# A hybrid decoder layer on eight cores: four convolution taps in one half of the rows and three in the other are computed by ScalarE and GpSimd instead of TensorE

### Which function is being tuned?

```python
h = rms_norm(x, norm_pre_w, 1e-6)
proj = h @ w_in                                   # 2048 -> 11264
q, k, v, z_a, u_glu, z_c, ga, gc = jnp.split(proj, split_points, axis=-1)
...                                               # differential attention -> y_attn
u = u_glu + b_glu
u = u[..., :1024] * jax.nn.sigmoid(u[..., 1024:])          # GLU
u = causal_depthwise_conv(u, w_dw, b_dw)          # 31 taps per channel, 1024 channels
u = layer_norm(u, ln_g, ln_b, 1e-5)               # over the 1024 channels
u = jax.nn.silu(u) * jax.nn.silu(z_c)
y_conv = u @ w_pw2 + b_pw2
m = jax.nn.sigmoid(ga) * y_attn + jax.nn.sigmoid(gc) * y_conv
x = x + rms_norm(m @ w_out, norm_post_w, 1e-6)
```

### Which lines change?

In half 0, VectorE keeps its three taps and four more leave TensorE; in half 1 three leave it. For each of these taps ScalarE multiplies the shifted `uT` by the tap's weight per channel into a buffer `tm` (four buffers in half 0, two in half 1), and GpSimd adds that buffer to `yT` in place. TensorE has six sets of products in half 0 and seven in half 1. The square of a unit and its sums come two `tap` units after its own instead of one, and everything that read the finished `yT` waits for GpSimd's last addition (`ptap`).

```diff
--- before.py
+++ after.py
@@ -34,7 +34,7 @@
...
-          "factor_a": ("Rq", "Rxq"), "conv_a": ("yT", "ysq"), "tap_v": ("tap",), "stat_a": ("mu", "v2"), "end_a": ("gsq", "groot"),
+          "factor_a": ("Rq", "Rxq"), "conv_a": ("yT", "ysq"), "tap_v": ("tap",), "tap_p": ("ptap",), "tap_a": ("tm",), "stat_a": ("mu", "v2"), "end_a": ("gsq", "groot"),
...
@@ -111,6 +111,7 @@
 CAST_A = (2, 4, 7, 9, 11)
 SQ_FREED = {2: 0, 3: 1, 4: 2, 5: 3, 8: 5, 9: 6, 10: 4, 11: 8}
 RAW = (2,)
+LATE = 2
 
 
 class Half:
@@ -132,7 +133,8 @@
             self.fg = ((0, 448), (448, 448))
             self.slots = ((0, 1), (1, 2), (3, 2), (5, 2))
             self.fill = ((('v', 1), ('z', 0)), (('z', 1), ('v', 2)), (('z', 2, 3), ('v', 3)), (('z', 4, 5, 6, 7),))
-        self.taps, self.nq = (3, 7) if half == 0 else (0, 8)
+        self.taps_v, self.taps_p, self.nq = (3, 4, 6) if half == 0 else (0, 3, 7)
+        self.taps = self.taps_v + self.taps_p
         self.nh = self.no + self.halo
         self.nu = self.no + 32
         self.nt = self.no // 128
@@ -261,13 +263,15 @@
     assert mx.at <= m.at
     cw = m.f32(CW_N)
     w4v = cw[:, 0:32 * H.nq].rearrange("p (c k) -> p c k", c=8)
-    wtap = cw[:, 224:248].rearrange("p (c k) -> p c k", c=8)
+    wtap = cw[:, 32 * H.nq:32 * H.nq + 8 * H.taps].rearrange("p (c k) -> p c k", c=8)
     lamv = cw[:, 256:512]
     Sx = m.f32(NX) if NX else None
     sq_at = m.at
     u4 = m.bf(4 * NU).rearrange("p (j n) -> p j n", j=4)
-    wdg = [m.bf(1024)[:, 0:128 * H.nq].rearrange("p (k n) -> p k n", k=4 * H.nq) for k in range(2)]
+    wdg = [m.bf(128 * H.nq).rearrange("p (k n) -> p k n", k=4 * H.nq) for k in range(2)]
     ysq = m.f32(FM)
+    if NX:
+        tm = [m.f32(FM) for k in range(2)]
     mq = Bump(r1, sq_at)
     xsq = [mq.f32(4 * n) for n in (XM, XM, XS)]
     m.at = max(m.at, mq.at)
@@ -280,6 +284,9 @@
     mz = Bump(r1, z_at)
     zat = [mz.f32(512) for k in range(2)]
     m.at = max(m.at, mz.at)
+    if not NX:
+        tm = [m.f32(FM) for k in range(4)]
+        assert m.at <= 2 * (34816 + 13824)
     Rx = Bump(r1, rx_at).f32(NX) if NX else None
 
     m = Bump(r1, sq_at)
@@ -528,7 +535,7 @@
             c = nc_[0]
             nc_[0] += 1
             add('conv', c)
-            taps.extend(range(c * NG, c * NG + NG))
+            taps.extend(range(c * NG, c * NG + NG + (LATE if c == 7 else 0)))
             if c + 1 < 8:
                 add('shift', c + 1)
                 add('wd', c + 1)
@@ -1266,7 +1273,7 @@
     def squared(m):
 
         cc, (c, n) = m // NG, H.fg[m % NG]
-        w.wait_ge(*(made('tap', m, H.taps - 1) if H.taps else made('yT', m)))
+        w.wait_ge(*made('ptap', m, H.taps_p - 1))
         if m > NG:
             w.wait_ge(*made('s2', m - 1))
         out = M.ysq[:, 0:n] if cc else M.s2[:, c:c + n]
@@ -1342,10 +1349,18 @@
                 eng.activation(out=M.yT[:, cc, c:c + n], in_=bank(4 + m % 2, n), func=AF.Identity, bias=M.bdw[:, cc:cc + 1]).then_inc(*done('yT', m))
         elif what == 'tap':
             m, = a
-            if m:
-                squared(m - 1)
-            if m == 8 * NG - 1:
-                squared(m)
+            if m == 0:
+                w.wait_ge(*made('cw'))
+            for t in range(H.taps_p):
+                if t == 2 and m >= LATE:
+                    squared(m - LATE)
+                if m < 8 * NG:
+                    cc, (c, n) = m // NG, H.fg[m % NG]
+                    at, shift, k = m * H.taps_p + t, c + 2 + H.taps_v + t, len(M.tm)
+                    if at >= k:
+                        w.wait_ge(*made('ptap', (at - k) // H.taps_p, (at - k) % H.taps_p))
+                    eng.activation(out=M.tm[at % k][:, 0:n], in_=M.uT[:, cc, shift:shift + n], func=AF.Copy,
+                                   scale=M.wtap[:, cc, H.taps_v + t:H.taps_v + t + 1]).then_inc(*done('tm', m, t))
         elif what == 'za':
             n, g, tiles = a
             w.wait_ge(*made('rcol', 'own'))
@@ -1468,7 +1483,7 @@
 
         cc, (c, n) = m // NG, H.fg[m % NG]
         y = M.yT[:, cc, c:c + n]
-        for t in range(1, 1 + H.taps):
+        for t in range(1, 1 + H.taps_v):
             w.wait_ge(*(made('tap', m, t - 2) if t > 1 else made('yT', m)))
             eng.scalar_tensor_tensor(out=y, in0=M.uT[:, cc, c + 1 + t:c + 1 + t + n], scalar=M.wtap[:, cc, t - 1:t], in1=y,
                                      op0=ALU.mult, op1=ALU.add).then_inc(*done('tap', m, t - 1))
@@ -1611,11 +1626,10 @@
                               in1=M.w4v[:, cc, :].unsqueeze(2).to_broadcast([128, 4 * H.nq, 32]), op=ALU.mult).then_inc(*done('wdg', cc))
         elif what == 'tap':
             m, = a
-            tapped(m)
-            if m > NG:
-                summed_up(m - 1)
-            if m == 8 * NG - 1:
-                summed_up(m)
+            if m < 8 * NG:
+                tapped(m)
+            if m >= NG + LATE:
+                summed_up(m - LATE)
         elif what == 'consts':
             w.wait_ge(*made('cf'))
             eng.tensor_scalar(out=M.sublnw, in0=M.sublnw, scalar1=1.0 - LAM_INIT, scalar2=None, op0=ALU.mult).then_inc(*done('subln'))
@@ -1642,7 +1656,7 @@
             eng.reciprocal(out=M.s2, in_=M.s2).then_inc(*done('v3'))
         elif what == 'ln':
             cc, = a
-            w.wait_ge(*(made('tap', cc * NG + NG - 1, H.taps - 1) if H.taps else made('yT', cc * NG + NG - 1)))
+            w.wait_ge(*made('ptap', cc * NG + NG - 1, H.taps_p - 1))
             w.wait_ge(*made('mu'))
             eng.tensor_tensor(out=M.yT[:, cc, :], in0=M.yT[:, cc, :], in1=M.s1, op=ALU.subtract).then_inc(*done('ln', cc, 0))
             w.wait_ge(*made('v3'))
@@ -1857,6 +1871,18 @@
                 w.wait_ge(*made('u2', 7))
                 w.wait_ge(*made('neglam'))
             eng.dma_start(out=M.wopb[pi % 2].rearrange("p w a n -> p (w a n)"), in_=io["wop"][pi]).then_inc(*landed('wop%d' % (pi % 2), pi))
+        elif what == 'tap':
+            m, = a
+            NG = len(H.fg)
+            if m < 8 * NG:
+                cc, (c, n) = m // NG, H.fg[m % NG]
+                y = M.yT[:, cc, c:c + n]
+                w.wait_ge(*(made('tap', m, H.taps_v - 1) if H.taps_v else made('yT', m)))
+                for t in range(H.taps_p):
+                    w.wait_ge(*made('tm', m, t))
+                    if t:
+                        w.wait_ge(*made('ptap', m, t - 1))
+                    eng.tensor_tensor(out=y, in0=y, in1=M.tm[(m * H.taps_p + t) % len(M.tm)][:, 0:n], op=ALU.add).then_inc(*done('ptap', m, t))
         elif what == 'zev':
             cc, g, b = a
             c0, n = H.fg[g]
@@ -2125,8 +2151,7 @@
     wpad = np.zeros((32, 1024), np.float32)
     wpad[1:] = inputs['w_dw'][0]
     cw[:, 0:32 * H.nq] = wpad.reshape(8, 4, 8, 4, 32)[8 - H.nq:].transpose(1, 4, 2, 3, 0).reshape(128, 32 * H.nq)
-    if H.taps:
-        cw[:, 224:248] = inputs['w_dw'][0][0:3].reshape(3, 8, 128).transpose(2, 1, 0).reshape(128, 24)
+    cw[:, 32 * H.nq:32 * H.nq + 8 * H.taps] = inputs['w_dw'][0][0:H.taps].reshape(H.taps, 8, 128).transpose(2, 1, 0).reshape(128, 8 * H.taps)
     lam = np.concatenate([inputs['lambda_q1'][0], inputs['lambda_k1'][0], inputs['lambda_q2'][0], inputs['lambda_k2'][0]])
     cw[:, 256:512] = lam[None, :]
     cb = np.zeros((128, CB_N), np.float32)
```

### Where does the old version spend its time?

One profiled execution on the slowest core, in us unless ns is written; L12 is line 12 of the kernel. 1 busy time (PEld: TensorE's weight loads), 2 busy tenths in 40 slices (PEclk: granted clock), 3 DMA queues, 4 the chain that ended last, 5 costly groups with the idle time before them and its releaser, 6 DMA issues.

```text
span 1100.8 us, 20808 instructions; the slowest of 8 cores (1090.5 to 1100.8 us)
## 1 busy us (share of the span) xinstructions
PE 1057.4 (96%) x7904; PEld 663.0 (60%) x7904; DVE 561.4 (51%) x1218; ACT 326.0 (30%) x519; POOL 123.2 (11%) x216
## 2 busy tenths in 40 slices
PE   3899999999999999999999999999999999999997
PEld 1455557886666677777665566666666666644443
DVE  4684676767557225677678433333333333315333
ACT  3652223331101056776674211111111111102111
POOL 0120100101011101111231011010101100000000
PEclk9999999999999999999999999999999999999999
DMA  8979676654666453330272261545717354064443
GB/s 199 277 101 207 116 148 129 120 101 88 132 126 126 84 118 62 70 74 23 49 129 40 39 116 21 96 56 98 134 24 151 59 94 78 1 192 172 153 153 137
DMA packets 50669, 118.07 MB, mean 107 GB/s; under 512 B 6657, under 2 KB 13057, under 8 KB 47234
## 3 DMA queue, kind: packets, MB, share of 16 engines
q0 software_dynamic: 27072, 62.93, 34.9%
q1 hardware_dynamic: 23490, 53.71, 16.0%
HBM read 162.95 MB, written 16.59 MB: 163 GB/s over the span
## 4 chain that ended last, share of the span: by engine, by line
PE 90%; DMA 3%; issue 2%; DVE 2%; ACT 1%; POOL 1%; SPq 0%; DVEq 0%; ACTq 0%; POOLq 0%
PE ps L1214 22%; PE ps L1035 11%; PE ps L1255 11%; PE ps L1075 7%; PE ps L1236 6%; PE ps L1142 6%; PE ps L1223 6%; PE ps L1107 5%; PE ps L1186 5%; PE ps L1175 3%; PE ps L1062 2%; PE ps L1092 2%; PE ps L1155 2%; DMA wring<-wp 1%; DMA zoz<-xf 1%
## 5 line engine op out<-in xcount | busy, mean ns | idle before, releaser
L1214 PE MATMUL ps<-hTo,wring 128*128 128x384 bf16 x1536 | 257.6, 326 | 0.0
L1214 PEld LDWEIGHTS ps<-hTo,wring 128*128 128x128 bf16 x1536 | 150.1, 98 | 98.9
L1851 POOL DMA_DIRECT2D wring<-wp x168 | 89.3, 546 | 627.2 <-PE ps L1214 235.5
L1428 ACT ACTIVATE zoz<-zoz 128x384 f32<-128x384 f32 x96 | 50.2, 525 | 308.4 <-DVE zoz L1787 308.4
L1035 PE MATMUL ps<-hTo,wring 128*128 128x384 bf16 x768 | 125.1, 326 | 0.0
L1787 DVE TENSOR_TENSOR zoz<-ps,R 128x384 f32<-128x384 f32 x96 | 53.4, 558 | 127.9 <-PE ps L1214 127.2
L1035 PEld LDWEIGHTS ps<-hTo,wring 128*128 128x128 bf16 x768 | 75.1, 98 | 49.8 <-issue 0.2
L1397 ACT ACTIVATE r<-ps 128x1024 bf16<-128x1024 f32 (+2 forms) x104 | 88.9, 910 | 30.2 <-PE ps L1155 30.0
L1075 PE MATMUL ps<-hTo,wring 128*128 128x384 bf16 x480 | 78.9, 326 | 0.5 <-DVE both L1592 0.5
L1790 DVE TENSOR_TENSOR zoz<-ps,zoz 128x384 f32<-128x384 f32 x48 | 26.7, 557 | 99.5 <-PE ps L1236 97.5
L1062 PE MATMUL ps<-hTo,wring 128*128 128x384 bf16 x288 | 51.6, 340 | 24.5 <-DMA wring<-wp 19.0
(11 more groups left out here) (142 smaller groups left out, 1176.4 us busy)
## 6 DMA issues: line engine op xcount, KB each, us to landing
wring<-wp POOLq DMA_DIRECT2D x168, 256.0 KB, 7.2
r<-usc SPq DMA_DIRECT2D x32, 295.2 KB, 6.2
hTo<-xr SPq DMA_DIRECT2D x9, 1024.0 KB, 6.4
r<-xf SPq DMA_DIRECT2D x10, 768.0 KB, 10.0
both<-wop POOLq DMA_DIRECT2D x4, 1024.0 KB, 16.0
zoz<-wop POOLq DMA_DIRECT2D x4, 1024.0 KB, 15.1
r<-wout POOLq DMA_DIRECT2D x4, 1024.0 KB, 20.9
wring<-wout POOLq DMA_DIRECT2D x4, 1024.0 KB, 11.9
```

The source lines that it names most:

```text
L1214: mm = eng.matmul(bank(b0 + k, n), lhsT=wv[:, dc, cs], rhs=M.hTo[:, dc, H.halo + c0:H.halo + c0 + n], start=(dc == 0), stop=(dc == 15))
L1851: eng.dma_start(out=M.wring[:, 4096 * slot + 1024 * c:4096 * slot + 1024 * (c + 1)], in_=io["wp"][k, :, 1024 * c:1024 * (c + 1)]).then_inc ...
```

### How long did it take before?

| | before |
|---|---|
| time, median of 3 runs | 1100.83 us (1099.3 to 1101.91) |
| profiled execution: time, span of the slowest core | 1102.39 us, 1100.8 us |
| cores 0, 2, 4, 6 (half 0) | 1096.8, 1100.8, 1095.6, 1096.5 us |
| cores 1, 3, 5, 7 (half 1) | 1094.4, 1094.1, 1090.5, 1092.2 us |
| granted TensorE clock, mean | 0.991 to 0.998 |
| busy, core 2: PE, DVE, ACT, POOL | 1057.4, 561.4, 326.0, 123.2 us |
| share of PE in the chain that ended last | 90% |
| PE line L1092 (the convolution) in that chain | 2% |

### What did the forecast say?

The prediction took TensorE to bound the kernel where the change acts, even cores setting the time: 4.0 us off for fewer products, 0.4 given back, 1100.8 - 3.6 = 1097.2 us, range 1094.0 to 1101.5.

### Did it help?

Change in run time: +4.1%.

| | before | after |
|---|---|---|
| time, median of 4 | 1101.01 us (1099.3 to 1101.91) | 1147.9 us (1141.55 to 1171.39) |
| ratio | | 1.0413, 95% interval 1.0386 to 1.0441 |
| profiled execution: time, span of the slowest core | 1102.39, 1100.8 us | 1141.55, 1139.9 us |
| cores 0, 2, 4, 6 (half 0) | 1096.8, 1100.8, 1095.6, 1096.5 us | 1139.9, 1131.2, 1130.4, 1129.6 us |
| cores 1, 3, 5, 7 (half 1) | 1094.4, 1094.1, 1090.5, 1092.2 us | 1137.7, 1115.7, 1113.4, 1118.6 us |

A forecast was written before the change was run, and what follows sets the result against it.

The forecast's parts named there:

- TensorE bounds the kernel there, and what it no longer does comes off the end.: Convolution block into next projection block: TensorE sets the time; 96 of 672 products fewer in half 0 save 4.0 us.
- VectorE's three taps stay, at 616 ns each.: Half 0's convolution units: VectorE keeps its three taps at an unchanged 616 ns each, with GpSimd's additions following them.
- GpSimd has 11.6 us of work in 19.3.: Half 0, each block of three units: GpSimd's additions at about 0.96 us make 11.6 us of work in 19.3 us.
- ScalarE 7.0 us more.: Half 0, each 19.3 us block: ScalarE's products at 0.58 us add 7.0 us beside about 5.2 us of other work.
- Nearly all stays hidden; give back 0.4 us.: Half 0: the added ScalarE and GpSimd work stays nearly all hidden; 0.4 us lost to an occasional late eviction or sigmoid.
- The way to slower: ScalarE, held by buffers that GpSimd frees, comes late to the two banks; 1 us in each block, 1104.8 us.: Convolution evictions: late ScalarE costs TensorE 1 us in each of eight blocks, 8 us against 4.0 saved; slower overall 0.14.
- Half 1 ends some 5 us earlier anyway.: Half 1's (odd) cores end some 5 us before the even cores, which set the time; its own saving is 3.1 us.

### Why was the prediction wrong?

The main cause: GpSimd's additions hold up VectorE. In half 0 GpSimd made 96 additions of 384 columns, 1.15 us each, and a VectorE operation with both tensor inputs in SBUF takes as long as the addition beside it and the gap behind that: the `s2` sum went from 0.55 to 1.38 us, the GLU product from 0.61 to 1.20, a tap (part of them fell outside the additions) from 0.62 to 0.85. Whether VectorE stands still for the whole of it or runs at a part of its rate, the traces don't tell. The same additions put into the kernel before, on data that nobody reads, made the `s2` sum just as long (1.38 us) and the even cores 25.0 us slower (1098.7 to 1123.7). With the additions cut to 8 columns, and everything else of the change kept, VectorE's operations had their old lengths and the even cores were 2 us ahead of before.

How it reaches the end: three rounds of VectorE's work, one per GLU unit and one of them with the product for the next convolution's weights, took 20.5 us, while TensorE's block of three units and a convolution took 18.8 us (15.71 + 3.10). VectorE was full (37 to 38 of 40 us) from 140 to 180 us and fell behind. ScalarE, in order behind VectorE's results, came to the convolution's banks late, and TensorE, which has only two of them, stood still four times, 7.8 us the longest. The first and longest stop comes through VectorE and ScalarE alone. In the chains of the three later ones GpSimd's four additions in a row, about 1.15 us each, stand between VectorE's taps and ScalarE's next step; with twelve buffers instead of four they are gone from the chain, and the stops are still there (19.4 us on core 0 against 23.9). Around the stops the granted clock fell below 1, and part of the loss is that.

Step by step:

- "TensorE bounds the kernel there, and what it no longer does comes off the end." Right about before and about the saving: 4.0 us forecast, 0.44 us in each of eight blocks measured, 3.5 us. With GpSimd's additions cut to 8 columns in half 0 and half 1 as before, the even cores were 2.6 us faster.
- "VectorE's three taps stay, at 616 ns each." This step failed, and with it the sum: they took 845 ns, and the `s2` sum and the GLU product, which the sum doesn't name, 2.5 times and nearly twice as long as before. The forecast took VectorE's durations from a trace in which GpSimd did no arithmetic in this stage, and treated the two engines' loads as separate. VectorE's load per unit was read nowhere in the sum, only ScalarE's and GpSimd's.
- "GpSimd has 11.6 us of work in 19.3." 0.96 us per addition was forecast from an operation with one bf16 input; with two f32 inputs it was 1.15, so 13.8 us, and 15.3 with the gaps between them (5.11 us for four). Beside some 2.2 us of issuing weight loads it still fits into the block's 18.8 us; it was not what gave first, but all of it is time in which VectorE can be held up.
- "ScalarE 7.0 us more." Near: 0.61 us each for 0.58 forecast, so 7.3 us. In the changed kernel ScalarE of core 0 is busy 20.7 to 24.2 us of each 40 from 100 to 260 us.
- "Nearly all stays hidden; give back 0.4 us." It gave back 35.7 us on the even cores: 32.2 slower than before in a second measurement of the changed kernel, beside 3.5 saved. From that measurement, core 0, 100 to 340 us: TensorE busy 213.9 of 240 us, 26.1 us idle where the kernel before had 1.1 on that core (140 to 180 us; from 100 on its other stretches are full). So 25.0 us of new idle time less 3.5 saved is 21.5, and core 0 took 1127.8 us, 30.3 more than the even cores' 1097.5 before; the other 9 or so are not traced one by one; they go with products that ran at a granted clock of 0.95, 0.88, 0.87 and 0.96 in the four stretches of 40 us from 140 us on.
- "The way to slower: ScalarE, held by buffers that GpSimd frees, comes late to the two banks; 1 us in each block, 1104.8 us." The place was right, late evictions at the two banks, but the main reason and the size were not. With twelve buffers instead of four, TensorE still waited 19.4 us on core 0 and the even cores were still 24.8 us slower than before; waiting for those buffers is worth about 7 us of 32, known to some 3 us. Some 3 us more, beyond the 25.0 of the additions alone, are not assigned by any run.
- "Half 1 ends some 5 us earlier anyway." That was one execution. Over eleven executions of the kernel before, beside the second measurement, the medians are 1097.5 us for even and 1096.8 for odd cores. With half 0 freed of the additions' length the time stayed the same (0.9997, 0.9987 to 1.0007), since an odd core then ended last. So 3.5 us on half 0 alone would have bought at most a fraction of itself, even had nothing gone wrong there, and half 1, from which the change takes taps as well, got slower by it (below).

In the first measurement (ratio 1.0413) one pair of cores was slower still. In the trace it was cores 0 and 1, with a granted clock of 0.81 until about 349 us and 1139.9 us for core 0, where the other even cores took 1129.6 to 1131.2. In two further executions it was cores 2 and 3, at mean clocks of 0.960 to 0.967, with 1140.7 and 1151.9 us for core 2. In the second measurement the same kernel showed no such stretch and a ratio of 1.0287. The median of the even cores is the same in both, 1130.0 and 1129.7 us, so the slowdown that the change carries with it is the latter ratio; why a pair held the low clock stays open.

Half 1 was slower too: with the additions cut to 8 columns in both halves its cores took 1105.2 us against 1098.5. The trace shows the shifted copies of the convolution's input issued late by the SP engine, behind a load that waits for ScalarE and VectorE, and landing in 8.2 us instead of 6.7 at the median. That was argued from the trace and not tested by itself.

### What carries over to other kernels?

Before work goes to an idle GpSimd, list what VectorE does in the same stretch and mark the operations whose tensor inputs are both in SBUF: count each of them as lasting at least as long as the GpSimd operation beside it (here 1.35 us beside one of 1.15), and see whether VectorE still keeps up with TensorE. Independent dummy work on the engine in question is a cheap and clean way to price such a collision before anything else is rebuilt. And with eight cores in two roles, take the gap between the roles from several executions, or a saving in one role is promised to a metric that the other role holds.

### What did the runs show of the hardware?

GpSimd and VectorE collide, and by operand: beside GpSimd's additions a VectorE `tensor_tensor` with two SBUF inputs took 1379 ns instead of 553, the one with an input in PSUM 545 instead of 554. The `s1` sum, of the same size and with two SBUF inputs, but started just before the additions, took 588 instead of 552. GpSimd's own additions were 1153 ns in the changed kernel and 1158 on the dummy tiles. The Trainium skill, "SBUF — State Buffer", section "Who interferes with whom", states it so: "A DVE instruction with two SBUF inputs contends with a GpSimd instruction that reads SBUF". The traces agree, and also where the same section excepts an instruction with at most one SBUF input.

The granted clock was 1.00, which is 2.4 GHz, until TensorE first stopped. In the second measurement of the changed kernel, core 0, it read 0.81 in the stretch of 10 us of which TensorE stood 7.8, and after that stretches below 1 and at 1.00 in turn; the readings below 1 lie between the two levels, 1.2 and 2.4 GHz:

```profile
170.00:180.00 10.00, 2.19 (x52) 1.22 (x48) 8.44 (x13) 5.71 (x10) 8.08 (x9) 0.81 0.10 32
...
190.00:200.00 10.00, 6.71 (x91) 5.09 (x88) 9.79 (x10) 5.57 (x11) 7.94 (x7) 1.00 0.15 29
200.00:210.00 10.00, 7.04 (x62) 5.01 (x63) 6.76 (x7) 3.46 (x7) 8.02 (x10) 0.66 0.26 62
```

In the trace of the first measurement cores 0 and 1 did not get back to 1.00 behind the stops. From 260 us on, with no further stop, they read a flat 0.81, neither of the two levels, until about 349 us, and 1.00 from 350 us on. Cores 2 and 3 of the same die were at 1.00 from 300 us on; core 2:

```profile
300.00:310.00 10.00, 10.00 (x63) 6.05 (x62) 9.65 (x8) 0.00 (x0) 2.12 (x4) 1.00 0.74 138
```

The Trainium skill, "TensorE: Matmul & The Clock Gate", section "Seeing it yourself", names 13/16 as a further level and says it takes the whole die. The number agrees. The extent does not: in this trace it held two cores of the die and not all four, and in the trace of the second measurement none of the eight cores held it.
